# Weight tiles taken in runs of one kind: a 512-column product and a 256-column product in place of three 256-column ones, and no separate offsets of the weight slots

**Trace summary.** One profiled execution on the slowest core, in us unless ns is written; L12 is line 12 of the kernel. 1 busy time (PEld: TensorE's weight loads), 2 busy tenths in 40 slices (PEclk: granted clock), 3 DMA queues, 4 the chain that ended last, 5 costly groups with the idle time before them and its releaser, 6 DMA issues.

```text
span 2193.5 us, 37978 instructions
## 1 busy us (share of the span) xinstructions
PE 2183.2 (100%) x15116; PEld 2015.5 (92%) x15116; DVE 1621.4 (74%) x1917; ACT 1161.6 (53%) x1466; POOL 68.0 (3%) x47
## 2 busy tenths in 40 slices
PE   9999999999999999999999999999999999999998
PEld 9889888999999998888898999889999999998887
DVE  8779676888888877667766767787888666675555
ACT  6554546655555554444646555565555555554444
POOL 0004200000000000000000200000000000000000
PEclk9999999999999999999999999999999999999999
DMA  8767376678888876778575556757887655555553
GB/s 325 276 204 249 135 277 241 199 272 298 284 292 288 294 243 238 299 270 306 191 268 181 184 173 190 271 211 250 290 286 251 229 192 194 194 193 197 196 191 115
DMA packets 208149, 517.46 MB, mean 236 GB/s; under 512 B 12320, under 2 KB 46624, under 8 KB 183856
## 3 DMA queue, kind: packets, MB, share of 16 engines
q1 hardware_dynamic: 203200, 513.38, 67.0%
q10 hardware_dynamic: 4848, 2.65, 0.4%
HBM read 513.88 MB, written 2.11 MB: 235 GB/s over the span
## 4 chain that ended last, share of the span: by engine, by line
PE 96%; DVE 2%; ACT 1%; issue 0%; POOL 0%; ACTq 0%; DVEq 0%; POOLq 0%
PE ps L2191 16%; PE ps L2193 16%; PE ps L2192 16%; PE ps L2076 14%; PE ps L2078 14%; PE ps L2077 14%; PE ps L2164 1%; DVE w_lo L1223 1%; PE ps L2173 1%; PE ps L2580 0%; DVE raw L1243 0%; PE ps L2436 0%; ACT w_hi L607 0%; PE ps L2410 0%; PE ps L2362 0%
## 5 line engine op out<-in xcount | busy, mean ns | idle before, releaser
L1223 DVE TENSOR_TENSOR w_lo<-raw,w_hi 128x1024 fp32r<-128x1024 f32 x757 | 933.9, 1246 | 513.8 <-ACT w_hi L607 513.0
L607 ACT ACTIVATE w_hi<-raw 128x1024 fp32r<-128x1024 f32 x757 | 796.0, 1059 | 834.2 <-PE ps L2193 416.1
L2191 PE MATMUL ps<-a_hl,w_hi 128*128 128x256 f32 x3136 | 866.8, 276 | 1.7 <-DVE w_lo L1223 1.7
L2193 PE MATMUL ps<-a_hl,w_lo 128*128 128x256 f32 x3136 | 865.7, 276 | 0.0
L2192 PE MATMUL ps<-a_hl,w_hi 128*128 128x256 f32 x3136 | 865.7, 276 | 0.0
L2191 PEld LDWEIGHTS ps<-a_hl,w_hi 128*128 128x128 f32 x3136 | 588.6, 188 | 2.1 <-issue 2.0
L2192 PEld LDWEIGHTS ps<-a_hl,w_hi 128*128 128x128 f32 x3136 | 588.6, 188 | 0.1
L2193 PEld LDWEIGHTS ps<-a_hl,w_lo 128*128 128x128 f32 x3136 | 588.6, 188 | 0.0
L2076 PE MATMUL ps<-w_hi,a_hl 128*128 128x512 f32 x1216 | 475.4, 391 | 0.0
L2078 PE MATMUL ps<-w_hi,a_hl 128*128 128x512 f32 x1216 | 473.3, 389 | 0.0
L2077 PE MATMUL ps<-w_lo,a_hl 128*128 128x512 f32 x1216 | 473.2, 389 | 0.0
(11 more groups left out here) (277 smaller groups left out, 1406.8 us busy)
## 6 DMA issues: line engine op xcount, KB each, us to landing
raw<-in_w_up SPq DMA_DIRECT2D x176, 1024.0 KB, 5.1
raw<-in_w_mod SPq DMA_DIRECT2D x96, 1024.0 KB, 5.0
raw<-in_w_down SPq DMA_DIRECT2D x88, 1024.0 KB, 4.8
raw<-in_w_in SPq DMA_DIRECT2D x86, 1024.0 KB, 5.4
raw<-in_w_out SPq DMA_DIRECT2D x32, 1024.0 KB, 5.6
x<-in_x SPq DMA_DIRECT2D x2, 1024.0 KB, 8.2
region<-gate_rows ACTq DMA_DIRECT2D x2, 1024.0 KB, 9.0
out_x<-x SPq DMA_DIRECT2D x8, 256.0 KB, 2.4
```

Source lines behind the costliest of these rows:

```text
L607: nc.scalar.activation(hi_of(hh), raw[:, n % RAW_SLOTS, half * HALF:(half + 1) * HALF], ACT.Copy).then_inc(hi_ready, 1)
L1223: v.tensor_tensor(lo_of(hh), raw[:, n % RAW_SLOTS, half * HALF:(half + 1) * HALF], hi_of(hh).bitcast(F32), ALU.subtract).then_inc(lo_ready, 1)
L2191: mmul(main_part, hi_of(hh, wc), a[:, kt, 0, :], start=first and kk == 0, stop=end, skip_group_check=True)
L2193: mm = mmul(low_part, lo_of(hh, wc), a[:, kt, 0, :], start=False, stop=end, skip_group_check=True)
```

**Timings so far.**

| What | Before |
|---|---|
| Median of 3 executions | 2195.61 us (2195.58 to 2195.62) |
| The profiled execution | 2195.62 us |
| Its span, first to last instruction | 2193.5 us |
| TensorE matmuls (PE) busy | 2183.2 us (100%), 15,116 instructions |
| TensorE weight loads (PEld) busy | 2015.5 us (92%), 15,116 |
| VectorE (DVE) busy | 1621.4 us (74%) |
| ScalarE (ACT) busy | 1161.6 us (53%) |
| DMA, mean over the span | 236 GB/s |
| Granted TensorE clock, mean (1.0 is full speed) | 0.999 |
| Chain of waits that ended last | PE 96%, DVE 2%, ACT 1% |

**Computes.**

```python
def first_block(x, attn_norm_g, w_in, ..., w_up, conv_w, conv_b, w_down):
    h = rmsnorm(x, attn_norm_g)
    z = h @ w_in                         # 2048 x 5200
    ...                                  # pooling mixer and indexed attention
    x = x + jnp.concatenate([y_pool, y_attn], axis=-1) @ w_out
    x = x + conv_ffn(rmsnorm(x, ffn_norm_g), w_up, conv_w, conv_b, w_down)   # 2048 x 11264, 5632 x 2048
    return x

def second_block(x, c, w_mod, b_mod, ...):
    mod = (c_act @ w_mod[l] + b_mod[l])[:, None, :]      # 2048 x 12288, one row
    ...
    y = hybrid_mixer(h, w_in[l], conv_w[l], gate_w2[l], gate_b[l], gla_norm_w[l], w_out[l])   # w_in 2048 x 6160
    x = x + g_m * rmsnorm_2(y, mix_post_w[l])
    h = rmsnorm_2(x, ffn_pre_w[l]) * (1 + sc_f) + sh_f
    y = conv_ffn_2(h, w_up[l], ffn_conv_w[l], w_down[l])  # 2048 x 11264, 5632 x 2048
    x = x + g_f * rmsnorm_2(y, ffn_post_w[l])
    return x
```

**Modification.**

`half_M` learns to hand out its two passes one by one: `rounded`, one 512-column matmul for each tile (`hi` weights against both parts of the activations), and `remaining`, one 256-column matmul (`lo` weights against the rounded part). `parts_apart`, three 256-column matmuls for each tile, is gone; `half_S` is the same two passes for layout S. A chunk of two halves goes through `chunk_in_runs`: an even chunk takes both rounded passes and then both remaining ones, an odd chunk the reverse, and the half slots are given back in the second passes. `slot_offsets` keeps one offset for `w_hi` and `w_lo` together, 16 elements, and only for the first pair of the second input projection and its rest; M, S and the first W pair lose theirs.

```diff
 def slot_offsets():
-    by_layout = {"W": ({"in1": (0, 32), "in2": (16, 48)}), "M": (16, 48), "S": (16, 48)}
-    wanted = {}
...
-                if layout == "W":
-                    for hh in (*range(first, first + 16), 2 * PH[name].rest, 2 * PH[name].rest + 1):
-                        wanted[hh] = by_layout[layout][name]
-                elif layout != "T":
-                    for hh in range(first + (8 if layout == "M" and i == 0 else 0), first + 16):
-                        wanted[hh] = by_layout[layout]
...
+    shifted = {2 * PH["in2"].rest + n for n in range(2)}
+    first = 2 * PH["in2"].pairs[0].m0
+    shifted.update(range(first, first + 16))
+    offsets = []
     for hh in range(2 * len(RAW_OF) + 4):
...
+        if hh in shifted:
+            offsets.append(OFF_LINE)
+        else:
+            offsets.append(NEXT_PERIOD if hh % HL_SLOTS and offsets[hh - 1] and hh - 1 not in APART else 0)
+    return offsets
...
-            at = HALF * (hh % HL_SLOTS) + HI_OFFSET[hh]
+            at = HALF * (hh % HL_SLOTS) + OFFSET[hh]
             return w_hi[:, at + cols.start:at + cols.stop]
...
-            at = HALF * (hh % HL_SLOTS) + LO_OFFSET[hh]
+            at = HALF * (hh % HL_SLOTS) + OFFSET[hh]
             return w_lo[:, at + cols.start:at + cols.stop]
...
-            def half_M(dst, hh, kts, first, last, r, a=a_hl, bank_free=None, pair_done=None):
+            def half_M(dst, hh, kts, first, last, r, a=a_hl, bank_free=None, pair_done=None, halves_apart=False):
...
                 def rounded():
+                    if halves_apart:
+                        pe.wait_ge(hi_ready, hh + 1 + 16 * r)
...
+                if halves_apart:
+                    return rounded, remaining
...
-            def parts_apart(dst, hh, kts, width, first, last, r=0, a=a_hl):
-                pe.wait_ge(lo_ready, hh + 1 + 16 * r)
-                for kk, kt in enumerate(kts):
-                    for ft in range(width // P):
...
-                        mmul(main_part, hi_of(hh, wc), a[:, kt, 0, :], start=first and kk == 0, stop=end, skip_group_check=True)
-                        mmul(low_part, hi_of(hh, wc), a[:, kt, 1, :], start=False, stop=False, skip_group_check=True)
-                        mm = mmul(low_part, lo_of(hh, wc), a[:, kt, 0, :], start=False, stop=end, skip_group_check=True)
-                return mm
+            def half_S(dst, hh, kts, first, last):
...
+                def rounded():
+                    pe.wait_ge(hi_ready, hh + 1)
+                    for kk, kt in enumerate(kts):
+                        for ft in range(2):
+                            mm = mmul(dst[:, BLOCK * ft:BLOCK * (ft + 1)], hi_of(hh, columns(kk, ft)),
+                                      a_hl[:, kt, :, :].rearrange("p l s -> p (l s)"), start=first and kk == 0,
+                                      stop=last and kk == len(kts) - 1, skip_group_check=True)
+                    return mm
...
+                def remaining():
+                    pe.wait_ge(lo_ready, hh + 1)
+                    for kk, kt in enumerate(kts):
+                        for ft in range(2):
+                            mm = mmul(dst[:, BLOCK * ft + S:BLOCK * (ft + 1)], lo_of(hh, columns(kk, ft)), a_hi[:, kt, :],
+                                      start=False, stop=False, skip_group_check=True)
+                    return mm
+                return rounded, remaining
...
+            def chunk_in_runs(c, parts):
+                (rounded0, remaining0), (rounded1, remaining1) = parts
+                if c % 2 == 0:
+                    rounded0()
+                    rounded1()
+                    remaining0().then_inc(w_used, 1)
+                    remaining1().then_inc(w_used, 1)
+                else:
+                    remaining0()
+                    remaining1()
+                    rounded0().then_inc(w_used, 1)
+                    rounded1().then_inc(w_used, 1)
...
                                 for half in range(2):
                                     if layout == "S":
                                         kts = [2 * KC * (c % 2) + KC * half + kk for kk in range(KC)]
-                                        mm = parts_apart(main(c // 2), hh + half, kts, S, c % 2 + half == 0, c % 2 + half == 2)
...
+                                        parts.append(half_S(main(c // 2), hh + half, kts, c % 2 + half == 0, c % 2 + half == 2))
+                                        continue
...
+                                    parts.append(half_M(quad(blk), hh + half, kts, c + half == 0, c == BLOCK_CHUNKS - 1 and half == 1, r,
+                                                        a_raw_up if early else a_hl, halves_apart=True))
...
+                                chunk_in_runs(c, parts)
```

More of the change, by code:

```diff
@@ L176, in slot_offsets @@
 def slot_offsets():
-    by_layout = {"W": ({"in1": (0, 32), "in2": (16, 48)}), "M": (16, 48), "S": (16, 48)}
-    wanted = {}
[L180 to L183, removed]
-                if layout == "W":
-                    for hh in (*range(first, first + 16), 2 * PH[name].rest, 2 * PH[name].rest + 1):
-                        wanted[hh] = by_layout[layout][name]
-                elif layout != "T":
-                    for hh in range(first + (8 if layout == "M" and i == 0 else 0), first + 16):
-                        wanted[hh] = by_layout[layout]
-    hi, lo = [], []
-    for hh in range(2 * len(RAW_OF) + 4):
[L192 to L199, removed]
+    shifted = {2 * PH["in2"].rest + n for n in range(2)}
+    first = 2 * PH["in2"].pairs[0].m0
+    shifted.update(range(first, first + 16))
+    offsets = []
+    for hh in range(2 * len(RAW_OF) + 4):
+        if hh in shifted:
[3 more added lines that the diff above has]
+    return offsets
+OFFSET = slot_offsets()
 def slot_used_by(hh):
@@ L205, in slot_used_by @@
     after = hh - 3 - HL_SLOTS if hh - 3 in APART else hh - 3
-    into_next = hh % HL_SLOTS < HL_SLOTS - 1 and any(offsets[hh] > offsets[after] for offsets in (HI_OFFSET, LO_OFFSET))
+    into_next = hh % HL_SLOTS < HL_SLOTS - 1 and OFFSET[hh] > OFFSET[after]
     return max(own, after) if into_next else own
@@ L2181, in half_M, with columns @@
                 return rounded()
-            def parts_apart(dst, hh, kts, width, first, last, r=0, a=a_hl):
-                pe.wait_ge(lo_ready, hh + 1 + 16 * r)
-                for kk, kt in enumerate(kts):
-                    for ft in range(width // P):
-                        wc = slice(kk * width + ft * P, kk * width + (ft + 1) * P)
-                        main_part, low_part = dst[:, BLOCK * ft:BLOCK * ft + S], dst[:, BLOCK * ft + S:BLOCK * (ft + 1)]
-                        end = last and kk == len(kts) - 1
-                        mmul(main_part, hi_of(hh, wc), a[:, kt, 0, :], start=first and kk == 0, stop=end, skip_group_check=True)
-                        mmul(low_part, hi_of(hh, wc), a[:, kt, 1, :], start=False, stop=False, skip_group_check=True)
-                        mm = mmul(low_part, lo_of(hh, wc), a[:, kt, 0, :], start=False, stop=end, skip_group_check=True)
-                return mm
+            def half_S(dst, hh, kts, first, last):
+                def columns(kk, ft):
+                    return slice(kk * S + ft * P, kk * S + (ft + 1) * P)
+                def rounded():
[14 more added lines that the diff above has]
+                return rounded, remaining
@@ L2245, in body @@
                                     pe.wait_ge(epi_done, b)
-                                if name == "up1" and i0 == 1 and blk == 0:
-                                    pe.wait_ge(act_ready, 8 * (f + i0) + 2 * c + 2)
+                                parts = []
                                 for half in range(2):
@@ L2250, in body @@
                                         kts = [2 * KC * (c % 2) + KC * half + kk for kk in range(KC)]
-                                        mm = parts_apart(main(c // 2), hh + half, kts, S, c % 2 + half == 0, c % 2 + half == 2)
[L2252 to L2257, removed]
+                                        parts.append(half_S(main(c // 2), hh + half, kts, c % 2 + half == 0, c % 2 + half == 2))
+                                        continue
+                                    kts = [KC * K_ORDER[name][c] + 2 * half + kk for kk in range(2)]
+                                    early = name == "up1" and i0 == 0
+                                    parts.append(half_M(quad(blk), hh + half, kts, c + half == 0, c == BLOCK_CHUNKS - 1 and half == 1, r,
+                                                        a_raw_up if early else a_hl, halves_apart=True))
+                                if name == "up1" and i0 == 1 and blk == 0:
+                                    pe.wait_ge(act_ready, 8 * (f + i0) + 2 * c + 2)
+                                chunk_in_runs(c, parts)
                                 if between:
```

**Estimate beforehand.** TensorE's issue intervals were taken as the bound. 7.5 ns more over 3200 tiles gave +24 us, W pairs 5 us at most, longer runs perhaps cutting the sum to about +12 us: 2218 us predicted, between 2206 and 2225.

**Effect.** Slower: a run takes 0.97% more time than it did.

| What | Before | After |
|---|---|---|
| Median | 2195.61 us | 2216.74 us (2216.43 to 2217.27) |
| Ratio, 95% interval | | 1.0097 (1.008 to 1.0114) |
| The profiled execution | 2195.62 us | 2218.2 us |
| Its span | 2193.5 us | 2216.1 us |
| Instructions of PE and of PEld, each | 15,116 | 11,916 |

What follows compares the result with a forecast made beforehand.

Steps and rivals of the forecast that it cites:

- the price of a tile: M and S: each of 3200 weight tiles goes from 0.340 us to 0.3475 us, 7.5 ns more, +24 us in all.
- the W pairs: W pairs lose or move their offsets: roughly 750 matmuls each going from 113 to 119 ns would add 5 us at most.
- What bounds: TensorE where the change acts: matmuls cover 2183.2 of 2193.5 us, waits only 1.7 us, so issue intervals make the sum.
- The step that missed: Runs growing from 16 to 32 halve whatever part of the 7.5 ns is change of form; sum falls to about +12 us.
- The other side: Long runs issue at 113.3 ns per 256 columns, tile 0.340 us, about 2195 us; chances 0.07 same, 0.05 faster.

**Why the prediction was right.**

It forecast 2218 us; 2216.74 was measured. The main term, the price of a tile, was read rightly; that the number fits so closely is in part luck, since steady stretches overstate the sum over all tiles and the W pairs cost less than allowed.

**What bounds.** It took TensorE's issue intervals for the only term. That held: after the change TensorE sat idle 0.0 us before the matmuls of M and S.

**The price of a tile.** The prediction read it from blocks that already ran the new form without an offset in the kernel before: 119.4 ns for a 256-column matmul of lo weights and 228.1 ns for a 512-column one, 347.5 ns a tile against 340. Measured after: 119.7 and 227.5, 347.2 ns. Over 3200 tiles that is 23.0 us, where it had 24; added up over all matmuls of these tiles it was 20.9 us, 6.5 ns a tile.

**The step that missed.** It held that part of the 7.5 ns might belong to the change from one form to the other, so that runs of 32 instead of 16 could bring the loss down to about 12 us. It had no row for the size of that part, and it is small: the first five rounded matmuls of a run take about 27 ns more than five later ones, 0.8 ns a tile in runs of 32. By these readings doubling the runs took 0.3 ns off a tile, less than the 0.6 ns that a hundredth of a microsecond makes over 16 matmuls. The 21.1 us of the medians lie near the full sum.

**The other side.** It would have ended at about 2195 us if long runs issued at 113.3 ns for each 256 columns. They issue at 119.7 ns in runs of 32, and at 120.0 from the third of a run on, so that condition was not met.

**The W pairs.** It allowed 5 us at most for their offsets. Added up from start to start, each pair took 1.0 us longer, 2.0 together: after the change both run in part at 113.3 ns, as before, and in part at 117.8.

**The main cause.** What the prediction did not ask is which part of the change costs. Before, a tile is three 256-column matmuls 113.3 ns apart, and they are that close only because the offsets put the weights at a suitable place against the activations: with the offsets alone taken away the kernel took 2257.9 us and each matmul 120.0 ns, 62.3 us more. The new form takes back 41.2 us of this. Within a run its 256-column lo matmuls come 120.0 ns apart, the same price without offsets, but a tile pays it once instead of three times; its 512-column ones settle at 226.7 ns, twice 113.3, after a start that costs 0.8 ns a tile. It does not take back all, and the offsets would not have saved it: with before's offsets put back into the changed kernel a tile takes 350.9 ns and the kernel 2229.0 us, and with before's offsets and only the first two matmuls merged, tile by tile, 353.3 ns and 2236.2 us. So the change costs 21.1 us because it gives up three passes whose weights are set off against the activations, in which a matmul of M comes every 113.3 ns, for a form that pays somewhere at all eleven pairs of offsets tried (345.3 to 353 ns a tile, 340 before).

**What the saved weight loads gave.** Nothing that can be seen: between 385 and 790 us weight loads went from filling the stretch to 358.6 of 405 us, with 1166.5 tiles done instead of 1192. The Trainium skill, page "TensorE: Matmul & The Clock Gate", section "LDWEIGHTS (loading the stationary operand)", puts a load at the number of its columns over 1.2, in ns; for 128 columns an estimate from that page is 107 ns. The trace's own record of one load lasts 188 ns and overlaps the next, and the measurement decides; what the runs show is that a load for every matmul still fits into 113.3 ns from start to start.

**What stays open.** The rule by which place and form make the price. Moving the weights by a whole period of 64 elements changes nothing (2218.1 us), and moving the activations by 48 with the weights at 0 brings 120.0 back to 113.3 ns in M, so it is not the weight slots alone. Nor is it place alone. After the change the first W pair has its weights 16 elements behind its activations throughout, and shows both values, six tiles at 20 us and three at 40 us:

```profile
19.79 0.28 PE L2067 MATMUL ps<-region_r,w_hi 128*128 128x256 f32 x1
...
21.91 0.28 PE L2067 MATMUL ps<-region_r,w_hi 128*128 128x256 f32 x1
...
39.95 0.28 PE L2067 MATMUL ps<-region_r,w_hi 128*128 128x256 f32 x1
...
40.97 0.28 PE L2067 MATMUL ps<-region_r,w_hi 128*128 128x256 f32 x1
```

That is 117.8 and then 113.3 ns for each matmul. It also began at 113.3, and the switches fall on interruptions: two starts 0.50 us apart at 17.4 us, and four other matmuls at 35.0 us. The same two values stand side by side in S with the activations moved. Three passes in M and S kept theirs across every such interruption, 113.3 to 113.8 ns with before's offsets and 119.8 to 120.0 without any, so the main cause does not hang on this. What it is of TensorE's past that counts, no run shows. That it is TensorE's two reads of SBUF that hold each other up is argued from the effect of place, not shown.

**What to carry to other kernels.**

When TensorE is dense and waits for nothing, read the distance between starts, form by form, and look for stretches that already run the new form: here such a block, run at two places of the kernel before, gave the price of a tile to within 0.3 ns. Read more than one stretch of it: after the change the W pairs came at 113.3 or 117.8 ns, with both operands at one place within 64 elements. Fewer instructions and fewer weight loads are no gain in themselves, and a layout that is tuned for one order of matmuls has to be measured again for another: here offsets worth 62 us in three passes cost 12 us in runs. To judge a combined change, run the four combinations of its two parts, since their effects did not add.

**What the runs showed of the hardware.**

- The interval of the same 256-column matmul, with nothing waited for and the clock granted in full, ranged from 113.3 to 120.0 ns by the place of its operands within 64 elements (256 bytes); that of a 512-column one, with the weights stationary, from 226.7 ns inside a run to 234.4 ns over a whole one.
- The place of either operand moves it: the weights' (113.3 to 120.0 ns with the offsets taken away), and the activations' (back to 113.3 ns with only them moved).
- Place alone does not fix it. In runs of 32, `w_lo` at 48 came at 117.8 ns with the `w_hi` of the runs between at 16, and at 113.7 with it at 40. In the first W pair after the change, matmuls with both operands at one place within 64 elements came at 113.3 ns, after an interruption at 117.8, and after another at 113.3 again.
- The Trainium skill, page "SBUF — State Buffer", section "Who interferes with whom", gives TensorE two independent read ports, one for the operand that streams and one for weight loads, and says that TensorE never waits on anyone. After the change M and S indeed show 0.0 us of waiting for another engine; but the interval of a 256-column matmul moved from 113.3 to 120.0 ns with the addresses of these two reads alone, and there the measurement decides.
